# A Conformer convolution: low parts and final additions moved between GpSimd and VectorE, taps divided anew

### Which function is being tuned?

```python
def conformer_conv(h, w_pw1, b_pw1, w_dw, b_dw, ln_g, ln_b, w_pw2, b_pw2):
    u = h @ w_pw1 + b_pw1                      # h = rmsnorm(x, mix_norm_g): 512 x 1024
    a, gate = jnp.split(u, 2, axis=-1)
    u = a * jax.nn.sigmoid(gate)
    u = causal_dwconv(u, w_dw, b_dw)           # 31 taps, one filter per channel
    u = jax.nn.silu(layernorm(u, ln_g, ln_b))
    return u @ w_pw2 + b_pw2                   # added to x
```

### What does the change do?

At the end of the fourth phase, VectorE adds the update to x itself, right behind the product that makes it, and then makes the normalized x and its low parts, one channel behind the other; ScalarE's part of that norm moves from the Conformer to the end of the feed-forward block. TensorE feeds two outputs side by side from chunks as they come (`beside`), ahead of the loop and behind it. Behind the loop VectorE makes the low parts too. In the loop, TensorE has 5 taps, GpSimd 11, VectorE 15; VectorE's second tap reads the PSUM copy of the values (`att`) shifted by one position; GpSimd makes the final addition of a channel in the middle of its next turn. In the last channel, TensorE takes 5 of VectorE's taps with a second set of diagonals, and VectorE makes the final addition.

```diff
-PE_TAPS = 6
-POOL_TAPS = 10
+PE_TAPS = 5
+POOL_TAPS = 11
+MORE_TAPS = 5
...
 # GpSimd
             if run[3]:
                 elsewhere(pre)
-                add_update()
+                elsewhere(upd)
             if run[4]:
-                low_parts()
+                elsewhere(pre)
+                elsewhere(pre)
...
                         if k > 1:
                             pool.wait_ge(c_pool, c * (POOL_TAPS - 1) + k - 1)
+                        elif c >= 2:
+                            pool.wait_ge(c_y, c - 1)
                         pool.tensor_tensor(con_p[:, c % 2, :], first_, con_x[:, k % 4, :], ALU.add).then_inc(c_pool, 1)
-                for c in range(DC):
-                    n = pre.next()
-                    pool.wait_ge(xh_ready, n)
-                    pool.tensor_tensor(con_zl[:, c, :], con_t[:, c % 2, :], con_zh[:, c, :].bitcast(F32), ALU.subtract).then_inc(xl_ready, 1)
+                        if k == POOL_TAPS // 2 + 1 and c:
+                            pool.wait_ge(c_part, c)
+                            pool.wait_ge(c_pool, c * (POOL_TAPS - 1))
+                            pool.tensor_tensor(con_y[:, c - 1, :], con_a[:, (c - 1) % 2, 0, :], con_p[:, (c - 1) % 2, :], ALU.add).then_inc(c_y, 1)
...
 # TensorE
+            def beside(hi, lo, fresh, lag, sums=False):
+                two = [(units.take(), banks.take()) for _ in range(2)]
...
+                    pe.wait_ge(*fresh(c))
+                    pe.matmul(lin[b][:, :], w_hi[s][:, c, :], hi[:, c, :], start=c == 0, stop=False)
+                    pe.matmul(lin[b][:, :], w_hi[s][:, c, :], lo[:, c, :], start=False, stop=False)
+                    done = pe.matmul(lin[b][:, :], w_lo[s][:, c, :], hi[:, c, :], start=False, stop=c == DC - 1)
...
+                for c in range(DC + lag):
+                    if c < DC:
+                        if sums:
+                            sum_square(c == 0, c == DC - 1)
+                        chunk(0, c)
+                    if c >= lag:
+                        chunk(1, c - lag)
...
+                    for k in range(more):
+                        j = PE_TAPS + POOL_TAPS + k
+                        if k == 0:
+                            pe.wait_ge(c_diag, c + 2)
+                        done = pe.matmul(att[:, c % 3, :], con_d[:, (c + 1) % 2, k, :], con_u[:, c % 2, j:j + T],
+                                         start=False, stop=k == more - 1)
...
                 for c in range(DC):
-                    output(xh, xl, (UC,), xs)
-                    output(xh, xl, (UC,))
+                    if c == 0:
+                        beside(xh, xl, lambda k: (xl_ready, xs + k + 1), 2)
+                    else:
+                        output(xh, xl, (UC,))
+                        output(xh, xl, (UC,))
...
-                project(con_zh, con_zl, (UC,), DC, lambda k: (xl_ready, first_ + k + 1))
+                beside(con_zh, con_zl, lambda k: (xl_ready, first_ + k + 1), 3)
+                project(con_zh, con_zl, (UC,), DC - 2)
...
 # ScalarE, in the loop over its taps
+                        if k == 3 and c == DC - 1:
+                            act.wait_ge(c_conv, c)
+                            for m_ in range(MORE_TAPS):
+                                done = act.activation(con_d[:, (c + 1) % 2, m_, :], c_("ident"), ACT.Copy,
+                                                      scale=col("conv_w_dw_2", c + (PE_TAPS + POOL_TAPS + m_) * DC))
+                            done.then_inc(c_diag, 1)
...
 # VectorE, norm_x (now called at the end of the fourth phase)
-                scaled(gain, g0)
+                dve.wait_ge(x_ready, (upd.n + 1) * DC)
+                for c in range(DC + 1):
+                    if c < DC:
+                        if c >= 2:
+                            dve.wait_ge(xl_ready, pre.last())
+                        dve.scalar_tensor_tensor(y[c % 2][:, :], x[:, c, :], col(gain, g0 + c), rs[:, :], ALU.mult, ALU.mult).then_inc(y_ready, 1)
+                    if c:
+                        dve.wait_ge(xh_ready, pre.next())
+                        dve.tensor_tensor(xl[:, c - 1, :], y[(c - 1) % 2][:, :], xh[:, c - 1, :].bitcast(F32), ALU.subtract).then_inc(xl_ready, 1)
...
                     elif k == 1:
-                        done = dve.tensor_scalar(part, con_u[:, c % 2, j:j + T], col("conv_w_dw_2", c + j * DC), None, ALU.mult)
+                        done = dve.tensor_scalar(part[:, 1:], att[:, 3, 0:T - 1], col("conv_w_dw_2", c + j * DC), None, ALU.mult)
...
                     dve.wait_ge(c_conv, c + 1)
-                    dve.tensor_tensor(con_a[:, c % 2, 0, :], con_a[:, c % 2, 0, :], att[:, c % 3, :], ALU.add).then_inc(c_own, 1)
+                    dve.tensor_tensor(con_a[:, c % 2, 0, :], con_a[:, c % 2, 0, :], att[:, c % 3, :], ALU.add).then_inc(c_part, 1)
+                    if c < DC - 1:
+                        return
                     dve.wait_ge(c_pool, (c + 1) * (POOL_TAPS - 1))
-                    dve.wait_ge(c_own, at.next())
+                    dve.wait_ge(c_part, c + 1)
                     dve.tensor_tensor(con_y[:, c, :], con_a[:, c % 2, 0, :], con_p[:, c % 2, :], ALU.add).then_inc(c_y, 1)
...
+                    own = CW - PE_TAPS - POOL_TAPS - (MORE_TAPS if c == DC - 1 else 0)
...
 # VectorE, behind the loop
-                for c in range(DC):
-                    n = pre.next()
-                    dve.wait_ge(xl_ready, n - 2)
-                    dve.scalar_tensor_tensor(y[c % 2][:, :], con_y[:, c, :], col("conv_ln_g_2", c), rs[:, :], ALU.mult, ALU.mult).then_inc(y_ready, 1)
+                for c in range(DC + 1):
+                    if c < DC:
+                        if c >= 2:
+                            dve.wait_ge(c_z, c - 1)
+                        dve.scalar_tensor_tensor(y[c % 2][:, :], con_y[:, c, :], col("conv_ln_g_2", c), rs[:, :], ALU.mult, ALU.mult).then_inc(y_ready, 1)
+                    if c:
+                        dve.wait_ge(xh_ready, pre.next())
+                        dve.tensor_tensor(con_zl[:, c - 1, :], con_t[:, (c - 1) % 2, :], con_zh[:, c - 1, :].bitcast(F32), ALU.subtract).then_inc(xl_ready, 1)
```

More of the change, by code:

```diff
@@ L460, in program @@
         c_own = sem("c_own")
+        c_part = sem("c_part")
         c_y = sem("c_y")
@@ L668, in _ @@
             pool.memset(eps[:, :], EPS).then_inc(eps_set, 1)
-            def low_parts(hi=xh, lo=xl):
-                for c in range(DC):
-                    n = pre.next()
-                    pool.wait_ge(xh_ready, n)
-                    pool.tensor_tensor(lo[:, c, :], y[c % 2][:, :], hi[:, c, :].bitcast(F32), ALU.subtract).then_inc(xl_ready, 1)
-            def add_update():
-                for c in range(DC):
-                    pool.wait_ge(t_ready, upd.next())
-                    pool.tensor_tensor(x[:, c, :], x[:, c, :], y[c % 2][:, :], ALU.add).then_inc(x_ready, 1)
             def elsewhere(counter):
@@ L760, in sum_square, with chunk @@
                 pe.matmul(stat[:, :], c_("ones"), sq[(squares.n - 1) % 2][:, :], start=start, stop=stop).then_inc(sq_used, 1)
[L762 to L768, removed]
+            def beside(hi, lo, fresh, lag, sums=False):
+                two = [(units.take(), banks.take()) for _ in range(2)]
+                def chunk(which, c):
+                    (s, t), (b, bt) = two[which]
+                    if c == 0:
+                        pe.wait_ge(lo_done[s], t + 2)
+                        pe.wait_ge(bank_free[b], bt + 1)
+                    pe.wait_ge(*fresh(c))
+                    pe.matmul(lin[b][:, :], w_hi[s][:, c, :], hi[:, c, :], start=c == 0, stop=False)
+                    pe.matmul(lin[b][:, :], w_hi[s][:, c, :], lo[:, c, :], start=False, stop=False)
+                    done = pe.matmul(lin[b][:, :], w_lo[s][:, c, :], hi[:, c, :], start=False, stop=c == DC - 1)
+                    if c == DC - 1:
+                        done.then_inc(unit_done[s], 1)
+                for c in range(DC + lag):
[5 more added lines that the diff above has]
+                        chunk(1, c - lag)
             def project(hi, lo, kcs, outputs, fresh=None):
@@ L1098, in conformer @@
             def conformer():
-                xs = norm_x()
+                for c in range(DC):
+                    sum_square(c == 0, c == DC - 1)
+                xs = pre.n
+                for c in range(DC):
+                    pre.next()
                 def taps(c):
@@ L1106, in taps @@
                         pe.wait_ge(c_y, c - 2)
+                    more = MORE_TAPS if c == DC - 1 else 0
                     for k in range(PE_TAPS):
-                        j = k
-                        done = pe.matmul(att[:, c % 3, :], con_d[:, c % 2, k, :], con_u[:, c % 2, j:j + T],
-                                         start=k == 0, stop=k == PE_TAPS - 1)
+                        done = pe.matmul(att[:, c % 3, :], con_d[:, c % 2, k, :], con_u[:, c % 2, k:k + T],
```

(39 more changed lines are left out.)

### Where does the old version spend its time?

The page is one execution under the profiler, slowest core; times in us unless marked ns, Lnnn a source line. Parts: engine busy times, 40 slices in busy tenths (PEclk is TensorE's granted clock), DMA queues, the critical chain, the costliest instruction groups (busy, mean ns, idle before and its releaser), DMA issues.

```text
span 2928.8 us, 34258 instructions
## 1 busy us (share of the span) xinstructions
PE 2786.8 (95%) x11819; PEld 2101.6 (72%) x11819; DVE 1642.2 (56%) x2246; ACT 1196.6 (41%) x1924; POOL 182.1 (6%) x165
## 2 busy tenths in 40 slices
PE   8999998999989989999979889999997998999999
PEld 6777786888867666888856457888875554788887
DVE  4444426776255746776239945554374676465532
ACT  4333324444243544444236544333243555433321
POOL 0000000000000000000026610000000222000000
PEclk9999999999999999999989889999997999999999
DMA  4222232333322112333312113333333000233332
GB/s 143 79 72 75 76 94 72 93 93 91 97 77 72 56 53 66 95 97 90 92 52 61 51 50 93 93 93 93 93 96 88 15 22 15 64 94 93 93 93 93
DMA packets 419615, 229.32 MB, mean 78 GB/s; under 512 B 7940, under 2 KB 411469, under 8 KB 419405
## 3 DMA queue, kind: packets, MB, share of 16 engines
q1 hardware_dynamic: 418172, 225.18, 26.2%
q10 hardware_dynamic: 1360, 3.08, 0.3%
HBM read 226.14 MB, written 2.10 MB: 78 GB/s over the span
## 4 chain that ended last, share of the span: by engine, by line
PE 83%; DVE 11%; ACT 4%; issue 1%; POOL 1%; DMA 1%; DVEq 0%; ACTq 0%; POOLq 0%; SPq 0%
PE lin L744 21%; PE lin L745 21%; PE lin L746 21%; DVE con_a L2384 2%; DVE w_lo L1939 2%; PE stat L760 2%; PE att L1002 1%; PE lin L1041 1%; PE att L873 1%; PE att L837 1%; PE att L838 1%; PE att L836 1%; ACT w_hi L1355 1%; PE lin L1064 1%; DVE n_sm L2293 1%
## 5 line engine op out<-in xcount | busy, mean ns | idle before, releaser
L1939 DVE TENSOR_TENSOR w_lo<-raw,w_hi 128x1024 fp32r<-128x1024 f32 x427 | 527.6, 1236 | 656.4 <-ACT w_hi L1355 642.4
L1355 ACT ACTIVATE w_hi<-raw 128x1024 fp32r<-128x1024 f32 x427 | 452.3, 1059 | 781.8 <-PE lin L746 691.5
L744 PE MATMUL lin<-xh,w_hi 128*128 128x512 f32 x1872 | 751.4, 401 | 10.1 <-POOL xl L675 6.8
L745 PE MATMUL lin<-xl,w_hi 128*128 128x512 f32 x1872 | 742.4, 397 | 0.0
L746 PE MATMUL lin<-xh,w_lo 128*128 128x512 f32 x1872 | 742.3, 397 | 0.0
L744 PEld LDWEIGHTS lin<-xh,w_hi 128*128 128x128 f32 x1872 | 352.7, 188 | 106.6 <-issue 15.0
L745 PEld LDWEIGHTS lin<-xl,w_hi 128*128 128x128 f32 x1872 | 353.0, 189 | 87.6 <-issue 3.6
L746 PEld LDWEIGHTS lin<-xh,w_lo 128*128 128x128 f32 x1872 | 352.8, 188 | 86.2
L744 PE MATMUL lin<-ffn_hi,w_hi 128*128 128x512 f32 x704 | 279.1, 396 | 0.0
L745 PE MATMUL lin<-ffn_lo,w_hi 128*128 128x512 f32 x704 | 279.1, 396 | 0.0
L746 PE MATMUL lin<-ffn_hi,w_lo 128*128 128x512 f32 x704 | 279.1, 396 | 0.0
(11 more groups left out here) (359 smaller groups left out, 3813.1 us busy)
## 6 DMA issues: line engine op xcount, KB each, us to landing
raw<-in_ffn_w_up SPq DMA_DIRECT2D x176, 512.0 KB, 3.8
raw<-in_ffn_w_down SPq DMA_DIRECT2D x64, 512.0 KB, 3.6
raw<-in_a_w_in SPq DMA_DIRECT2D x48, 512.0 KB, 3.8
raw<-in_ffn_w_down SPq DMA_DIRECT2D x32, 384.0 KB, 3.1
raw<-in_conv_w_pw SPq DMA_DIRECT2D x24, 512.0 KB, 3.9
raw<-in_nsa_w_in SPq DMA_DIRECT2D x21, 512.0 KB, 3.7
raw<-in_a_w_out SPq DMA_DIRECT2D x16, 512.0 KB, 3.5
raw<-in_w_kv SPq DMA_DIRECT2D x16, 512.0 KB, 3.8
```

The source lines that it names most:

```text
L744: pe.matmul(bank, w_hi[s][:, k, :], h, start=start and k == 0, stop=False)
L745: pe.matmul(bank, w_hi[s][:, k, :], l, start=False, stop=False)
L1355: act.activation(w_hi[s][:, :, :], raw[s][:, :, :], ACT.Copy).then_inc(hi_done[s], 1)
L1939: dve.tensor_tensor(w_lo[s][:, :, :], raw[s][:, :, :], w_hi[s][:, :, :].bitcast(F32), ALU.subtract).then_inc(lo_done[s], 1)
```

### How long did it take before?

| | before |
|---|---|
| median of 3 runs | 2929.95 us (2926.81 to 2932.71) |
| the profiled execution, time / span | 2930.64 us / 2928.8 us |
| busy: TensorE / VectorE / ScalarE / GpSimd | 2786.8 (95%) / 1642.2 (56%) / 1196.6 (41%) / 182.1 us (6%) |
| TensorE matmul instructions | 11819, 0.236 us of busy time each |
| granted TensorE clock, mean | 0.976 |
| update of x, from the first `y` to the last addition | 1497.10 to 1511.55 us |
| the loop's values `con_u`, second to eighth channel | 1555.59 to 1660.27 us, six turns of 17.4 us |
| granted clock from 1520 to 1530 us | 0.50 |

### What was predicted before the run?

It took buffer handovers between three engines to bound the ends, and VectorE and an equally full TensorE the loop. Gains of 2.7 + 6.5 + 4.5 - 2 + 6.5, about 18 us, gave 2912 us, range 2904 to 2921.

### Did it help?

The edit saved 0.52% of the run time.

The changed kernel takes 2914.93 us (2912.07 to 2916.15) where the kernel before takes 2929.95 us: a ratio of 0.9948, 95% interval 0.9937 to 0.9959, or 15.0 us less. Measured between the same events of the two traces, the stretches of the change account for it: they add up to 14.1 us of the 14.5 us between the two profiled executions.

The account below looks back on a forecast made before the run.

Parts of the forecast that it names:

- three terms for the ends: At the loop's two ends: 2.7 us from the update of x, 6.5 from the first split, 6.5 from the last.
- the term for the loop: In the loop, a turn falls from about 17.45 to 16.8 us: 4.5 us less over seven turns.
- The update of x: Ahead of the norm: both operations on VectorE instead of ending with a pair of GpSimd additions, 2.7 us less.
- The first split: Ahead of the loop: faster channels and two outputs fed side by side give 6.5 us.
- The last split: Behind the loop: 6.5 us less, after subtracting about 1 us because both weight slots come free nearly together.
- GpSimd's work in a turn: In the loop: rises from 12.66 to about 15.5 us by two operations of 1.42 us.
- The way to the other side: In the loop: GpSimd's wait stays about 4.5 us, a turn becomes 20 us; time about 2936 us.
- TensorE was taken to be as full as VectorE: In the loop: TensorE busy 17.00 of 17.00 us; one tap less saves it about 0.86 us.
- The tail: Last channel: GpSimd has one more tap and the previous channel's addition, ScalarE stops for five diagonals; 2 us given back.

### Why the sum was right and the loop's share of it was wrong

The forecast was 2912 us, range 2904 to 2921, and the kernel took 2914.9 us. Its three terms for the ends were too small, by 3.6 us together, and the term for the loop had the wrong sign and was off by 8.9 us. The errors cancelled in part, and that the time fell inside the range owes something to luck.

**The main cause.** The gain comes from the two ends of the Conformer, where activations are split into high and low parts ahead of the loop and behind it, and from the update of x ahead of them: with the ends changed and the loop left as before, the kernel took 2912.05 us, 18.7 us under the kernel before. Its largest part is the engine of the low parts: with them put back on GpSimd and all else as changed, the kernel took 10.4 us more (2925.35 us). The side by side feeding of two outputs is worth 4.4 us by medians (2919.35 us without it; the intervals overlap, and the traces show 3.3 us). The update of x is 3.2 us shorter by the traces; no run changed it alone. The three parts add up to 18.0 us.

**Why VectorE makes the ends shorter.** A low part takes 0.69 us there and 1.27 us on GpSimd, and there were two more costs. VectorE's `y`, the product that feeds the split, and GpSimd's operation held each other up: a `y` of 0.75 us took 1.75 us beside one. The Trainium skill, page "SBUF — State Buffer", section "Who interferes with whom", says that a VectorE instruction with two SBUF inputs contends with a GpSimd instruction that reads SBUF. The trace agrees: `y` reads both its tensors from SBUF, and with four buffers instead of two both engines were at work all the time and a pair of each took about 3.4 us. The other cost was that `y` and the SiLU's result had two buffers each, so that VectorE waited for GpSimd after every two channels. This mattered most behind the loop: with the low parts on GpSimd, four buffers cut the time from the first `y` to the last low part from 19.1 us to 14.6 us there, and from 15.4 us to only 14.2 us ahead of the loop.

**The ends, step by step.** The update of x was forecast at -2.7 us and was -3.2 us. The first split, up to the first `con_u`, was forecast at -6.5 us and was -7.2 us. The last split, up to the last update of x, was forecast at -6.5 us and was -8.9 us: 6.0 us of it up to the end of the last low part (19.1 to 13.1 us) and 2.9 us from there on (43.6 to 40.7 us). A channel was put at 1.8 to 1.9 us before and 1.45 to 1.55 us after. Behind the loop, two channels took 4.59 us before, which is 2.3 us each, and the low parts came every 1.39 us after (9.7 us for seven). TensorE's mean granted clock from the first `y` to the first update of x was 0.90 instead of 0.71; what this is worth by itself was not measured.

**The loop: wrong sign.** The forecast said that a turn, from one channel's `con_u` to the next, would fall from 17.45 to 16.8 us. It rose to 17.9 us, and the seven turns took 4.4 us more instead of 4.5 us less. Three readings of it failed, in whole or in part, and one fear did not come true.

- GpSimd's work in a turn was put at 15.5 us, its busy time before plus two operations of 1.42 us. Its busy time came out close to that, 30.32 us in two turns. But from the start of its first operation to the end of its last it took 16.3 us, because additions that build on each other started about 1.44 us apart though one was listed at 1.31 us; with a wait of 1.6 us for ScalarE this is the turn of 17.9 us. With six buffers instead of four between ScalarE and GpSimd, GpSimd no longer waited and the turn was still 17.25 us: its final addition, now beside VectorE's weight split, took 2.26 us.
- The turn was taken for GpSimd's own time plus a wait. It is a ring: ScalarE can write a scaled tap only when GpSimd has used the one four places earlier, so that between one `con_u` and the next lie six GpSimd additions, and then ScalarE's sigmoid and weight split and VectorE's weight split, two taps and the addition of its two partial sums. That addition rose from 0.70 to 1.8 us: before, GpSimd had ended its last tap of the turn at 1607.0 us when VectorE began it at 1607.2 us, and after the change GpSimd was in the middle of its taps. Six buffers, which take two additions out of the ring, brought 4.7 us.
- The way to the other side, a turn of 20 us because GpSimd's wait for scaled taps stays at 4.5 us, did not come: that wait fell to 1.6 us a turn.
- TensorE was taken to be as full as VectorE, since its busy time was 17.00 of 17.00 us. That was nearly so: before the change its own work of a turn took 17.20 us without a gap, and VectorE, with 17.45 us, set the turn. What was missed is that TensorE's outputs lay ready, 5.9 us ahead of `con_u` in the second channel and 8.0 us in the last, and that this lead could be spent. With six taps on TensorE, ten on GpSimd and all else as changed, TensorE again took 17.20 us for its turn, a turn from `con_u` to `con_u` took 16.7 us, the lead fell from 5.8 to 3.65 us, and the kernel took 2905.4 us. So over eight channels the sixth tap did not have to leave TensorE. The Trainium skill, page "Perfetto Trace Analysis", section "Identifying the Most-Contended Engine", says that the busy share of matmuls is not a good measure of how close a kernel is to roofline, and names the share of the peak arithmetic rate and the weight loads' busy share instead. In this trace neither busy share told which engine set the turn: the matmuls followed without a gap and the loads were busy for 11.64 of 17.20 us in both kernels, at turns of 17.45 and of 16.7 us.

**What this says of the change.** Taking the final addition and the slow second tap from VectorE was worth 6.6 us, by the difference between the ends alone (2912.05 us, runs from 2911.6 to 2912.9) and the ends with these two added, both with taps at 6, 10 and 15 (2905.4 us, runs from 2904.9 to 2910.1; this also holds the last channel's new division, and no run parts the three). Moving the eleventh tap from TensorE to GpSimd cost 9.5 us.

**The tail.** The last channel was forecast to give back 2 us and gave back 1.1 us.

### What carries over to other kernels?

An off-path engine that reads SBUF is not free work beside VectorE (a `y` rose from 0.75 to 1.75 us here): price a moved operation with what it does to the two-input operations next to it, on both engines, and follow the whole ring from one value to the next before a tap is moved. For a chain of operations that build on each other, take the time from start to start and not the busy time. A TensorE without a gap is no proof that it sets the time of a short loop: compare its own time for a turn with the turn, and see how far ahead its outputs lie. Where a stage starves TensorE, moving the feeder's operation to the engine that does it in half the time came with a higher granted clock here (0.64 to 0.90 ahead of the loop, 0.71 to 0.90 behind it).

### What did the hardware show unexpectedly?

Side by side, VectorE's and GpSimd's operations on two SBUF tensors took nearly as long as one after the other: a `y` of 0.75 us and a low part of 1.27 us each took about 1.7 us, so that the pair came every 1.7 us, where the two alone add up to 2.0 us. And a GpSimd addition that builds on the one before started about 1.44 us after it, though the listed duration of one was 1.31 us; two low parts, which do not build on each other, took 2.50 us together.
